# Converting the weights of the later stages to bf16 in DRAM during the attention stage of an 8-core decoder layer

### What is the reference?

```python
u = rms_norm(h, g_mix) @ w_in                   # q, k, v of both attention kinds
y = concat(diff_attention(qa, ka, va),          # 4 heads of 2 x 64, values of 128
           stick_breaking_attention(qs, ks, vs))  # 8 heads of 64
h = h + y @ w_out
h = h + cross_attention(rms_norm(h, g_cross), rms_norm(mem, g_mem), w_xq, w_xkv, w_xo)  # 256 memory tokens
a = square(relu(rms_norm(h, g_mlp) @ w_up))     # w_up 1024 x 4096
h = h + a @ w_down                              # w_down 4096 x 1024
return rms_norm(h, g_final)
```

### What does the change do?

In the attention stage every twentieth tile (tile 10, 30, 50, ...) runs one step of a pipeline over 104 pieces of 128x1024 of the later weights: the SyncE queue loads the next piece as float32, and GpSimd converts the piece before it (56 pieces with a multiplication by the gain, 48 as plain casts) and issues its store as bf16 to a scratch tensor in DRAM. There are 16 such steps in a unit, so the 105 steps end in the seventh unit. The third and the fourth stage load their weights from the scratch tensors as bf16 straight into place, in DMAs of 1 MB in turn on the queues of SyncE, ScalarE and GpSimd.

```diff
+        def bg_load(i):
+            name, src, k, n0, gc = bg_pieces[i]
+            P.dma("sp", lambda e: e.dma_start(out=bg_sf[i % 2], in_=src[k * 128:(k + 1) * 128, n0:n0 + 1024]),
+                  B_bgf[i % 2], writes=[B_bgf[i % 2]])
+
+        def bg_conv(j):
+            name, src, k, n0, gc = bg_pieces[j]
+            if gc is None:
+                P.op("pool", lambda e: e.tensor_copy(out=bg_sb[j % 2], in_=bg_sf[j % 2]),
+                     reads=[B_bgf[j % 2]], writes=[B_bgb[j % 2]])
+            else:
+                P.op("pool", lambda e: e.tensor_scalar(out=bg_sb[j % 2], in0=bg_sf[j % 2],
+                                                       scalar1=gcols[:, gc + k:gc + k + 1], scalar2=None,
+                                                       op0=ALU.mult),
+                     reads=[B_bgf[j % 2], B_const], writes=[B_bgb[j % 2]])
+            P.dma("pool", lambda e: e.dma_start(out=wbf[name][:, k, n0:n0 + 1024], in_=bg_sb[j % 2]),
+                  B_bgb[j % 2], reads=[B_bgb[j % 2]], writes=[B_wbf])
+
+        def bg_step():
+            i = bg_state["i"]
+            if i > len(bg_pieces):
+                return
+            bg_state["i"] = i + 1
+            if i < len(bg_pieces):
+                bg_load(i)
+            if i >= 1:
+                bg_conv(i - 1)
@@ in the tile loop of da_unit, and in that of sb_unit
+                if i % 20 == 10:
+                    bg_step()
@@ at the start of the third stage (pieces: w_out, w_xq, w_xkv, w_xo)
-        stage = [af.get(2048), af.get(2048)]
-        load_weight(Wo, wout_d, D, 1024, None, stage, stage_ring)
...
+        def load_bf(dst, name, nk, N):
...
+            step = 4096
+            for o in range(0, tot, step):
+                q = ("sp", "act", "pool")[qrr["i"] % 3]
+                qrr["i"] += 1
+                P.dma(q, lambda e, o=o: e.dma_start(out=flat[:, o:o + step], in_=srcf[:, o:o + step]),
+                      B_wl, reads=[B_wbf], writes=[B_w])
+        load_bf(Wo, "wo", 8, 1024)
...
@@ at the start of the fourth stage
-        load_weight(Wup, wup_d, D, 4096, 16, stage, stage_ring)
-        load_weight(Wdn, wdn_d, 4 * D, 1024, None, stage, stage_ring)
+        load_bf(Wup, "wup", 8, 4096)
+        load_bf(Wdn, "wdn", 32, 1024)
```

More of the change, by code:

```diff
@@ L228, in build_program @@
     h_scr = nc.dram_tensor("h_scr", [OWN, D], F32).ap()
+    wbf = {
+        "wo": nc.dram_tensor("wbf_wo", [128, 8, 1024], BF16).ap(),
+        "wxq": nc.dram_tensor("wbf_wxq", [128, 8, 1024], BF16).ap(),
+        "wxo": nc.dram_tensor("wbf_wxo", [128, 8, 1024], BF16).ap(),
+        "wkv": nc.dram_tensor("wbf_wkv", [128, 8, 2048], BF16).ap(),
+        "wup": nc.dram_tensor("wbf_wup", [128, 8, 4096], BF16).ap(),
+        "wdn": nc.dram_tensor("wbf_wdn", [128, 32, 1024], BF16).ap(),
+    }
     dbg = {}
@@ L242, in build_program @@
     B_out = P.buf("out", multi=True)
+    B_wbf = P.buf("wbf", multi=True)
     import contextlib
@@ L658, in build_program @@
         P.op("pool", lambda e: e.memset(onec, 1.0), writes=[B_small])
+        bg_sf = [af.get(1024), af.get(1024)]
+        bg_sb = [abf.get(1024), abf.get(1024)]
+        B_bgf = [P.buf("bgf0"), P.buf("bgf1")]
+        B_bgb = [P.buf("bgb0"), P.buf("bgb1")]
+        bg_pieces = []
+        for name, src, K, N, gc in (("wo", wout_d, D, 1024, None), ("wxq", wxq_d, D, 1024, 8),
+                                    ("wxo", wxo_d, D, 1024, None), ("wkv", wxkv_d, D, 2048, 24),
+                                    ("wup", wup_d, D, 4096, 16), ("wdn", wdn_d, 4 * D, 1024, None)):
+            for k in range(K // 128):
+                for n0 in range(0, N, 1024):
+                    bg_pieces.append((name, src, k, n0, gc))
+        bg_state = {"i": 0}
+        def bg_load(i):
[23 more added lines that the diff above has]
+                bg_conv(i - 1)
         Zs = [psum2[i][:].rearrange("p (h t) -> p h t", h=2) for i in range(2)]
@@ L916, in build_program @@
                 sb_unit(u, slot)
+        while bg_state["i"] <= len(bg_pieces):
+            bg_step()
         P.barrier()
@@ L935, in build_program @@
         Wkv = abf.get(8 * 2048, [8, 2048])
-        stage = [af.get(2048), af.get(2048)]
-        load_weight(Wo, wout_d, D, 1024, None, stage, stage_ring)
-        load_weight(Wxq, wxq_d, D, 1024, 8, stage, stage_ring)
-        load_weight(Wxo, wxo_d, D, 1024, None, stage, stage_ring)
-        load_weight(Wkv, wxkv_d, D, 2048, 24, stage, stage_ring)
+        B_wl = P.buf("wload")
+        qrr = {"i": 0}
+        def load_bf(dst, name, nk, N):
+            flat = dst.rearrange("p k n -> p (k n)")
+            srcf = wbf[name].rearrange("p k n -> p (k n)")
+            tot = nk * N
+            step = 4096
[5 more added lines that the diff above has]
+        load_bf(Wo, "wo", 8, 1024)
+        load_bf(Wxq, "wxq", 8, 1024)
+        load_bf(Wkv, "wkv", 8, 2048)
+        load_bf(Wxo, "wxo", 8, 1024)
         memT = abf.get(8 * 256, [8, 256])
@@ L1086, in build_program @@
         Wdn = abf.get(32 * 1024, [32, 1024])
-        stage = [af.get(1024), af.get(1024)]
-        load_weight(Wup, wup_d, D, 4096, 16, stage, stage_ring)
-        load_weight(Wdn, wdn_d, 4 * D, 1024, None, stage, stage_ring)
+        load_bf(Wup, "wup", 8, 4096)
+        load_bf(Wdn, "wdn", 32, 1024)
         gfin = af.get(1024)
```

### What does the profiler show before the change?

One profiled execution on the slowest core, in us unless ns is written; L12 is line 12 of the kernel. 1 busy time (PEld: TensorE's weight loads), 2 busy tenths in 40 slices (PEclk: granted clock), 3 DMA queues, 4 the chain that ended last, 5 costly groups with the idle time before them and its releaser, 6 DMA issues.

```text
span 8334.9 us, 107529 instructions; the slowest of 8 cores (8236.8 to 8334.9 us)
## 1 busy us (share of the span) xinstructions
PE 5847.5 (70%) x32592; PEld 2355.4 (28%) x32592; DVE 2448.7 (29%) x3153; ACT 5407.5 (65%) x7144; POOL 1170.2 (14%) x3718
## 2 busy tenths in 40 slices
PE   3999999677776767776767776667777671660777
PEld 1444444211113411112421112331111341220544
DVE  2455554234330033341023443003334001331000
ACT  2444544499996789996779997679999571110222
POOL 2121211110001110001021000111000112002222
PEclk9899998699997879997879998888999785775888
DMA  4333333400000010001010001010000003105000
GB/s 137 98 118 114 123 114 100 121 2 1 1 27 20 2 45 1 1 1 45 2 45 1 1 1 45 2 45 2 1 1 1 3 2 122 41 35 169 36 31 21
DMA packets 92288, 349.64 MB, mean 42 GB/s; under 512 B 8528, under 2 KB 13008, under 8 KB 85584
## 3 DMA queue, kind: packets, MB, share of 16 engines
q1 hardware_dynamic: 67408, 250.47, 10.1%
q0 software_dynamic: 24320, 92.28, 3.2%
HBM read 250.45 MB, written 92.27 MB: 41 GB/s over the span
## 4 chain that ended last, share of the span: by engine, by line
PE 45%; ACT 28%; issue 14%; DMA 5%; POOL 4%; DVE 3%; ACTq 1%; DVEq 0%; POOLq 0%; SPq 0%
ACT big L831 13%; ACT big L732 7%; PE pq L692 6%; PE pq L567 6%; PE pA L842 5%; PE pA L748 3%; PE pA L1120 3%; PE pA L844 3%; PE pB L1137 3%; ACT big L821 2%; ACT big L853 2%; PE pA L524 2%; PE pA L527 2%; PE pq L551 2%; PE pq L527 2%
## 5 line engine op out<-in xcount | busy, mean ns | idle before, releaser
L862 DVE TENSOR_TENSOR big<-big 128x1024 bf16<-128x1024 f32 (+3 forms) x1280 | 1364.1, 1066 | 2130.0 <-ACT big L853 1734.5
L842 PE MATMUL pA<-big 128*128 128x512 bf16 (+3 forms) x2560 | 925.2, 361 | 956.1 <-ACT big L831 492.1
L732 ACT ACTIVATE big<-pq 128x1024 bf16<-128x1024 f32 (+3 forms) x1280 | 1124.1, 895 | 417.3 <-PE pq L695 376.1
L831 ACT ACTIVATE big<-big 128x1024 bf16<-128x1024 f32 (+3 forms) x1280 | 1296.3, 1013 | 32.9 <-POOL big L710 27.2
L853 ACT ACTIVATE big<-pA 128x1024 bf16<-128x1024 f32 (+3 forms) x1280 | 1146.1, 895 | 119.1 <-PE pA L844 106.1
L821 ACT ACTIVATE big<-pq 128x1024 f32<-128x1024 f32 (+3 forms) x1280 | 1132.3, 885 | 0.0
L692 PE MATMUL pq<-big 64*128 64x512 bf16 (+3 forms) x2560 | 980.0, 383 | 57.6 <-DMA big<-q_scr 57.6
L695 PE MATMUL pq<-big 64*128 64x512 bf16 (+3 forms) x2560 | 980.5, 384 | 0.0
L844 PE MATMUL pA<-big 128*128 128x512 bf16 (+3 forms) x2560 | 953.6, 373 | 0.0
L842 PEld LDWEIGHTS pA<-big 128*128 128x128 bf16 x2560 | 248.9, 97 | 2056.5 <-issue 2056.5
L748 PE MATMUL pA<-big 128*128 128x129 bf16 x6144 | 580.6, 231 | 324.2 <-POOL big L710 163.2
(11 more groups left out here) (150 smaller groups left out, 6720.5 us busy)
## 6 DMA issues: line engine op xcount, KB each, us to landing
big<-x_all SPq DMA_DIRECT2D x128, 512.0 KB, 3.9
kT_scr<-big POOLq DMA_DIRECT2D x32, 1024.0 KB, 5.1
v_scr<-big POOLq DMA_DIRECT2D x32, 1024.0 KB, 5.7
big<-kT_scr SPq DMA_DIRECT2D x32, 1024.0 KB, 5.4
big<-v_scr SPq DMA_DIRECT2D x32, 1024.0 KB, 7.7
big<-w_up SPq DMA_DIRECT2D x32, 512.0 KB, 4.7
big<-w_down SPq DMA_DIRECT2D x32, 512.0 KB, 4.2
big<-wk SPq DMA_DIRECT2D x8, 1024.0 KB, 5.4
```

The costliest lines, as they stand in the source:

```text
L732: P.op("act", lambda e: e.activation(out=a_t[pi][:, :, c0:512], in_=Zs[i % 2][:, :, c0:512], func=AF.Exp, scale=0.125), reads=[B_Z[i % 2]] ...
L831: P.op("act", lambda e: e.activation(out=L_t[lk][:, :, c0:512], in_=e_t[k][:, :, c0:512], func=AF.Ln, bias=onec, scale=1.0), reads=[b, B_s ...
L842: e.matmul(Xb[0][:, c0:512], lhsT=mat, rhs=L_t[lk][:, 0, c0:512], start=st, stop=False, skip_group_check=True)
L862: P.op("dve", lambda e: e.tensor_tensor(out=a_t[ak][:, :, c0:512], in0=e_t[k][:, :, c0:512], in1=g_t[gk][:, :, c0:512], op=ALU.mult), read ...
```

### How fast was the old version?

| what | value |
|---|---|
| time, median of 2 | 8375.72 us (8375.38 to 8376.05) |
| the profiled execution: time / span of its slowest core | 8336.42 / 8334.9 us |
| attention stage | about 1.4 to 6.9 ms of the span |
| ACT busy, PE busy in 1340 to 7000 us (windows) | 4570.56 and 3911.49 of 5660 us |
| GpSimd busy in 1340 to 7000 us | 638.40 us |
| DMA share of the 16 engines in 1340 to 7000 us | 0.07 |
| GpSimd, bf16 cast of 128x1024 float32 (L354), mean | 1039 ns |
| GpSimd, issuing the store of h (L1075) | 0.84 us |
| granted clock of TensorE, mean of the slowest core | 0.863 |

### What happened to the run time?

The kernel now needs 2.0% less time.

The changed kernel took 8186.12 us (median of 11 runs) beside 8328.56 us for the kernel before on the same chips. Some runs of both kernels were some per cent longer, with a lower granted clock of TensorE on their slow cores, and the ratio compares the others only: it is 0.9796, 95% interval 0.9735 to 0.9856. So the change is faster, by 170 us, with 120 to 221 us inside the interval; whether it is faster by more than 2% stays open. The later stages repeat better if the median of the eight cores is taken. Attention, for one, took 5287.8 us in the kernel before and 5293.5 us in an experiment that left it as it was, so differences under some 6 us say nothing. From here on the comparison is stage by stage.

A forecast was written before the change was run, and what follows sets the result against it. Two stretches with TensorE almost still, 331.5 us of serial loads and conversions, were taken to bound the kernel where the change acts. 8375.7 - 217 + 115 = 8274, stated as 8270 us, range 8180 to 8350.

The forecast's parts named there:

- gain of about 217 us: Starts of third and fourth stage: conversions gone and bytes halved, 331.5 us of near-idle TensorE falls to 114.
- price of 115 us: Attention: about 65 us from GpSimd's masks, plus about 20 us in each of three units from late piece loads.
- the case held open, of 190 GB/s: Weight loads of stages three and four: eight cores at once hold the rate to 190 GB/s, gain 175 us.
- this part at 65 us: Attention, some 43 of 105 steps among masked tiles: 2 to 3 us per scaled piece, up to 1 per cast.
- the second part of the price: Differential units: piece load queues behind next unit's k and v, GpSimd waits at tile 30, about 20 us in each of three.
- The strongest way to the other side: Attention: GpSimd queue waits at most steps, 3 to 4 us each, lose 390 us; kernel 8550 us; over 2% slower: 0.03.

### Why the prediction came out too small

The forecast was 8270 us from 8375.7, a gain of 106; the change gave 170 us by the ratio of the runs (120 to 221) and 139 by the sum of the stages; the 31 us between the two lie within the interval, and no stage that the change touches shows them. The direction was right. The prediction gave a gain of about 217 us at the starts of the third and fourth stage and a price of 115 us in attention, which measured 232 and 93. That the time itself came out at 8186.12 us and not at 8270 is in part the base: the forecast started from two runs of the kernel before at 8375.7, and the median of ten was 8328.56, 47 us lower.

**What makes the kernel faster.** The main cause of the outcome is that at the start of the third and of the fourth stage, where TensorE stands still, 10.5 and 16.8 MB of ready bf16 weights are now loaded with many DMAs under way. Before, 21 and 33.6 MB of float32 went through two staging buffers, a load and its conversion in turn, with the DMA engines busy for 0.52 and 0.55 of the time. Everything behind attention shrank from 1431.6 to 1199.3 us (medians of the cores), the two stretches on one core from 125 and 210 us to 43 and 58. The runs split it. With four and six staging buffers and nothing else changed, the part behind attention fell by 138 us: loads now overlap with one another and with the conversions. With ready bf16 weights loaded one 512 KB piece at a time it fell by 121, and most of that is the 103 us of GpSimd's conversions (41.5 and 61.3) that had stood in the chain; the loads in a row stayed as many in the fourth stage, 32, and took 3.7 us instead of 4.2. Both together give 232. So the gain comes from two things, that loads and conversions no longer wait for one another, and that, once the loads overlap, there is half as much to load. The second is seen in the fourth stretch: with six buffers it was full of bytes, 110 us at 326 GB/s with the DMA engines busy for 0.98 of the time, and the bf16 weights took 58 us at 323 GB/s. Taking the conversions away matters only as far as they stood in the chain: in the run with six buffers GpSimd converted about as long as before, 62.66 us beside 61.34, and the fourth stretch still fell from 210 to 110 us. How much of the rest in the third stretch, 85 us against 43, belongs to the conversions and how much to the bytes was not tried.

**The gain was sized right.** The forecast took 269 GB/s from a 2 MB load and got 45 and 69 us, 114 for both stretches; they took 43 and 58, 101 in all. The rate fitted the third stretch, 278 GB/s, and the fourth moved 323, a fifth more. Five other cores moved 256 to 328 GB/s in the same 60 us counted from their own starts (two came to this stage later), and the case held open, of 190 GB/s with eight cores at once, did not come. The Trainium skill, HBM Reference, Specifications (TRN2), gives about 358 GB/s for each of two cores that stream together, and the measured 323 to 326 lies below that by a tenth. The three queues gave no higher rate than one: the single queue with six buffers reached 326 GB/s, beside 323 with three queues. That agrees with the Trainium skill, DMA: Bandwidth & Descriptors, Issuing engines are not separate DMA queues, by which DMAs of all issuing engines share the same 16 engines.

**The price was named rightly and split wrongly.** Attention pays 93 us, and what of it stands clear of the noise comes from GpSimd reaching the masks of the next tiles late when it converts a piece. A piece that is multiplied by the gain (a scaled piece) holds it for 2.85 us of conversion, 0.54 of waiting for its own result and 0.61 of issuing the store, 4.0 us together, a plain cast for about 2.2. In differential units, with a tile every 1.5 us near masks, that costs 3.9 and 1.5 us a step; in stick-breaking units 2 and 0.15. It is shown from three sides: with the steps in unmasked tiles attention lost at most 5 us, without the conversion but with the same traffic 3 to 4 (attention left as it was came out 6 us longer in one run), and with the steps alone it lost as much as in the change (93 us on core 5 in both, 100 and 93 by the medians). The forecast put this part at 65 us, with 2 to 3 us for a scaled and up to 1 us for a cast step: too little, because in differential units nearly the whole hold of a scaled piece is lost. In the program the scores of the tile after next are issued behind the product that waits, and at one such step the trace shows TensorE idle for 3.27 us and ScalarE for 3.70 behind it.

**The step that failed** is the second part of the price, about 20 us in each of three differential units, by which a piece's load would stand behind the next unit's k and v in the SyncE queue and GpSimd would wait for it at tile 30. Three times 20 and the 65 for the masks would make 125; the forecast put the whole at 115, so 50 for this part. The load did stand behind k and v, but GpSimd didn't wait: it came a little later than the load. In unit 0 the first load behind the k and v was issued at 2433.7 us and such loads landed after 4.6 (median of eight), and the conversion at tile 30 began at 2442.1, which leaves some 4 us; by the same sum units 1 and 2 have 3 and 2 us left. So the misjudged term is how late the load comes against tile 30. The next unit's k and v start some 9 us before the unit's first score, since they only wait for the unit before to let go of its buffers, the queue is free for the piece 48 us later, and tile 30 comes 46 us after the first score. That the price of this part was nothing is a matter of these few microseconds. The groups of the conversions show that they hardly waited for anything:

```profile
L693 POOL TENSOR_SCALAR big<-big 128x1024 bf16<-128x1024 f32 x56 | 161.7, 2888 | 6.0 <-DMA wbf_wup<-big 2.9 <-DMA wbf_wo<-big 0.8 <-DMA wbf_wxq<-big 0.8
...
L690 POOL CAST big<-big 128x1024 bf16<-128x1024 f32 x48 | 51.0, 1062 | 12.4 <-DMA wbf_wdn<-big 8.1 <-DMA wbf_wo<-big 2.2 <-DMA wbf_wxo<-big 2.0
```

GpSimd was idle 6.0 and 12.4 us in all in front of the 104 of them. So 50 us of waiting that was not there, less 28 us of mask waits that were underestimated, and 15 us of gain that was underestimated too, make the 37 us between the forecast net of 102 and the measured 139.

**The strongest way to the other side**, waits of 3 to 4 us at most of the 105 steps, so that attention loses 390 us, did not come near. Its size for one step was right for scaled pieces in differential units, 3.9 us, but only the 45 steps near masks lose anything, and most of these lose less.

### What carries over to other kernels?

Before work is moved out of a stretch in which the matmul engine waits, look at the DMA share there, the share of the time in which the DMA engines are busy. Here it was 0.52 and 0.55, the stretches were bound by a chain of small loads and conversions, and more buffers alone gave 138 of 232 us with no price elsewhere. Background work on an engine with a low busy share cost nothing here where the engine had nothing to hand over, and up to its full length, 3.9 of 4.0 us, where each tile waited for it: the same steps cost 93 us with every twentieth tile and at most 5 with the masked tiles left out. The steps in unmasked tiles with ready bf16 weights made the fastest of the complete forms tried, 225 us below the kernel before by the sum of the stages. Time such steps by what the engine owes next, not by its idle share.

### What did the runs show of the hardware that was not expected?

In the traces, cores of one kernel differ by TensorE's granted clock in stages that no run changed. In one execution of the kernel before, windows of the first 1400 us on core 1 and on core 4 (us, then the busy time of PE, PEld, DVE, ACT and POOL, granted clock, DMA share, GB/s):

```profile
0.00:1400.00 1400.00, 1226.79 (x6016) 565.35 (x6017) 648.00 (x1002) 610.11 (x1027) 286.93 (x336) 0.94 0.37 115
...
0.00:1400.00 1400.00, 1221.36 (x6363) 576.46 (x6364) 696.37 (x1066) 649.05 (x1094) 301.83 (x357) 1.00 0.38 122
```

At a granted clock of 0.94 core 1 did 6016 matmuls where core 4 did 6363 at 1.00, and attention began at 1615.5 us there and at 1524.2 on core 4. Over all the kernels' traces this start lay between 1514.7 and 1642.5 us, the late ones being one or two pairs of neighbouring cores, while attention itself took 5285 to 5302 us on every core of the kernel before. It is not only the first stage: in the run with the steps in unmasked tiles, two cores took 1262 and 1265 us behind attention and the other six 1187 to 1208. The MLP on core 5, one of the two, beside core 3:

```profile
7385.00:8065.00 680.00, 556.59 (x3182) 343.39 (x3180) 53.26 (x62) 161.55 (x390) 165.39 (x294) 0.77 0.06 22
...
7400.00:8016.00 616.00, 482.78 (x3200) 302.66 (x3200) 54.78 (x64) 166.52 (x400) 165.44 (x295) 0.89 0.07 26
```

About the same matmuls took 680 us at a granted clock of 0.77 and 616 at 0.89. What lowers the clock on two cores and not on the others is not shown. A difference of 1% in such a kernel is read more surely from its stages, by the median of the cores, than from its total.

On GpSimd a plain cast of 128x1024 from float32 to bf16 took 1.04 us and the same with a multiplication by a per-partition gain 2.85; on VectorE the cast took 0.69 in the kernel before.
